# Narrow expert groups without unsplit units: fifteen subtractions on GpSimd, and gate and up weights in 4-KB runs

## The chip, the cores and the metric

The kernel runs on one core of a Trainium2 chip. The metric is device time in microseconds (us) of one execution, the median of several; lower is better. Five engines work side by side, each through its own list of instructions in order, and wait for one another only through semaphores: TensorE (PE, with its weight load PEld shown apart), VectorE (DVE), ScalarE (ACT), GpSimd (POOL) and SyncE (SP, which here only issues the loads of weights).

## What is computed

One encoder layer on 256 tokens of width 2048, in float32: a normalised input projection, a long-convolution mixer and a spatial gating unit, their gated sum projected back, and then a mixture of experts. Only the last part is touched:

```
p_grp = softmax(h @ w_rg + b_rg);  grp = argmax(p_grp)          # one of 4 groups per token
top-2 of the 4 experts inside that group, comb = their weights
act = silu(h @ w_gate[e]) * (h @ w_up[e])                       # 2048 -> 512, 16 experts
out = sum over e of (act * comb[e]) @ w_down[e]                 # 512 -> 2048
```

All 16 experts' weights (16 x 3 x 4 MB) are read once.

## The kernel before, in words

**Units.** All weights stream through SBUF in units of 512 KB: a tile of 128 partitions x 2 x 512 floats. SP loads a unit into one of 16 slots (`raw`, slots 0 to 7, and `raw_more`, slots 8 to 15) in runs of 2 KB, each a row of 512 floats. Float32 products are made from two reduced-precision parts, so a unit is split: ACT copies it, rounded, to `w_hi` (line 420), DVE subtracts, `w_lo = raw - w_hi` (line 791), each into a ring of four slots (`SPLIT = 4`). PE multiplies the unit's two 128-row blocks: features by `w_hi` (line 1843), in wide groups also the features' low part by `w_hi` (line 1845), and features by `w_lo` (line 1848).

**Groups.** The experts run in four groups of four, p = 0 to 3. A group is 96 units: each expert has 8 gate units, 8 up units and 8 down units; the down units of expert e come behind the gate and up units of expert e + 1 (`GATE_AT`, `DOWN_AT`). `KINDS = [3, 2, 3, 2]`: groups 0 and 2 are wide (up to 128 tokens, three products, six matmuls a unit), groups 1 and 3 are narrow (up to 64 tokens; the high and low parts of their features lie side by side in the 128 columns, so two products, four matmuls a unit, give all).

**Unsplit units.** In the narrow groups two of every eight gate or up units, numbers 5 and 6 (`WHOLE`, `NATIVE`), are not split. PE multiplies them straight out of `raw` as full float32 (line 1837: two matmuls, recorded as four), with a float32 copy of the features, `x_whole`, that ACT makes when the features are gathered (line 645). That is 16 units of a group's 96; neither ACT nor DVE sees them.

**Gather.** Ahead of each group PE collects the group's tokens by a matmul of the token rows `wide_t` with a permutation `perm` (line 1804): 16 blocks of 128 neighbouring columns of the width.

**What sets the order.** Each engine's list is written out by hand: a loop over the units, with hooks behind fixed unit numbers for the steps between (silu and product, the transposes of the activations at line 1887, gather and scatter). ACT splits unit u only when PE is done with unit u - 4; SP loads unit u only when unit u - 16 has been subtracted (`lo_done`) or, if it was unsplit, multiplied (`unit_done`). POOL computes five small powers for the norms (line 394) and nothing else.

Of the kernel before, what the change touches and what calls it, by code (L numbers as in the profile page):

```python
# [26 lines left out]
F32 = mybir.dt.float32  # L27
F32R = mybir.dt.float32r
# [42 lines left out]
AHEAD = [sum(len(n) for n in NATIVE[:p]) for p in range(GROUPS + 1)]  # L71
FOLDED = [PER * KINDS[:p].count(2) for p in range(GROUPS)]
GENERAL = GROUPS

# [8 lines left out]
def whole_units(p):

    return NATIVE[p] if p < GROUPS else []


def split_of(p, u):

    return u - sum(1 for n in whole_units(p) if n < u)  # L90


def slot_user(p, u):

    k = split_of(p, u) - SPLIT
    if k < 0:
        return k
    return next(w for w in range(u) if w not in whole_units(p) and split_of(p, w) == k)


def build(nc, x, w_in, w_hy_out, w_sg_out, w_out, w_gate, w_up, w_down, b_in, filt_w3, hy_skip,
# [4 lines left out]
    with ctx:  # L106
# [6 lines left out]
        def region(name, words, *layouts):  # L113
# [12 lines left out]
        (mid_lo,), (x_whole,) = region(  # L126
            "region_m", CT * L,
            [("mid_lo", [P, CT * L], F32R)],
            [("x_whole", [P, UK * max(len(WHOLE), 1), HALF], F32)])
# [137 lines left out]
        def _(sp):  # L267
# [6 lines left out]

            def load_m(i8, p, u, src):

                if u - RAW_M in whole_units(p):
                    sp.wait_ge(unit_done, 8 * i8 + (u - RAW_M + 1))
                else:
                    sp.wait_ge(lo_done, split_count(i8, p, u - RAW_M))  # L280
# [118 lines left out]
        def _(act):  # L399
# [14 lines left out]
            def splits_m(i8, i, p, lo_, hi_, hooks={}):  # L414

                for u in range(lo_, hi_):
                    if u not in whole_units(p):
                        act.wait_ge(ld[u % RAW_M], loaded_m(i, u))
                        act.wait_ge(unit_done, 8 * i8 + (slot_user(p, u) + 1))
                        nc.scalar.activation(w_hi[:, split_of(p, u) % SPLIT], slot_m(u), ACT.Copy).then_inc(hi_done, 1)  # L420
                    for f in hooks.get(u, ()):
                        f()

# [213 lines left out]
            def gather_evac(n, q, src, kind):  # L637

                act.wait_ge(S["ga_mm"], 4 * n + q + 1)
                if kind == 2:  # L640
                    got = bank[:, src].rearrange("p (k s) -> p k s", k=4)
                    for kk in range(4):
                        k = 4 * q + kk
# [127 lines left out]
        def _(dve):  # L771
# [13 lines left out]
            def splits_m(i8, p, lo_, hi_, hooks={}):  # L785

                for u in range(lo_, hi_):
                    if u not in whole_units(p):
                        dve.wait_ge(hi_done, split_count(i8, p, u))
                        s = split_of(p, u) % SPLIT  # L790
# [665 lines left out]
        def _(pe):  # L1456
# [341 lines left out]
            def gather(n, q, dst, kind):  # L1798

                n = HALF if kind == 2 else CAP  # L1800
                for kk in range(4):
                    k = 4 * q + kk
                    for b in range(TB):
                        last = mm(bank[:, dst, kk * CAP:kk * CAP + n], wide_t[:, b, k * P:(k + 1) * P],  # L1804
                                  perm[:, b, 0:n], start=b == 0, stop=b == TB - 1)
                last.then_inc(S["ga_mm"], 1)

# [15 lines left out]
            def group(i8, i, p, first, last):  # L1823
# [5 lines left out]
                def products(u0, n, hi, lo, dst, start, stop, k0=0):  # L1829

                    for u in range(u0, u0 + n):
                        ks = [(j, k0 + UK * (u - u0) + j) for j in range(UK)]
                        opens, closes = start and u == u0, stop and u == u0 + n - 1
                        if u in whole_units(p):
                            pe.wait_ge(ld[u % RAW_M], loaded_m(i, u))
                            for j, k in ks:
                                last = mm(bank[0:HALF, dst], x_whole[:, k - UK * WHOLE[0]], slot_m(u)[:, j],  # L1837
                                          start=False, stop=False)
                        else:
                            s = split_of(p, u) % SPLIT  # L1840
                            pe.wait_ge(hi_done, split_count(i8, p, u))
                            for j, k in ks:
                                mm(bank[:, dst], hi[:, k], w_hi[:, s, j], start=opens and j == 0, stop=False)  # L1843
                                if kind == 3:
                                    mm(bank[:, dst], lo[:, k], w_hi[:, s, j], start=False, stop=False)  # L1845
                            pe.wait_ge(lo_done, split_count(i8, p, u))
                            for j, k in ks:
                                last = mm(bank[:, dst], hi[:, k], w_lo[:, s, j], start=False,  # L1848
                                          stop=closes and j == UK - 1)
# [207 lines left out]
```

## Time and profile before

| | us |
|---|---|
| median of 3 runs (1250.56 to 1251.48) | 1250.78 |
| the profiled execution, its own time | 1250.74 |
| its span in the trace | 1248.9 |
| first expert unit on PE | 682.7 |
| stretch of group 1 (narrow) taken below | 825 to 955 |
| stretch of group 2 (wide) | 955 to 1099 |
| stretch of group 3 (narrow) | 1099 to 1226 |
| tail behind the last subtraction | 1226 to 1248.9 |

Times in the trace count from the span's start. The profiled execution lies 0.04 us from the median, and 1.84 us of it lie outside the span, so what the span gains or loses is read as the change of the median. Two neighbouring instructions of DVE or ACT overlap by some 0.08 us in the records, so a row's duration is longer than the pitch at which they follow each other. PE's busy time includes modelled ends and says little on how well it is fed.

### The profile page before, as it was taken

How to read it: one execution, taken by the hardware profiler on the slowest of the kernel's cores; microseconds unless marked ns; L12 is line 12 of the kernel's file. 1: busy time of each engine (PE TensorE's matmuls, PEld its weight loads, DVE VectorE, ACT ScalarE, POOL GpSimd, SP SyncE). 2: the span in 40 equal slices, each digit the busy share in tenths (PEclk: the TensorE clock that was granted, in tenths of full speed). 3: DMA queues.
4: the chain of work that ended last, by engine and by line, in shares of the span. 5: the costliest groups of instructions: out<-in, count | busy, mean ns of one | idle time of the engine just before them, and what ended most of it. 6: DMA issues, size and time to landing. Idle time of an engine off the chain costs nothing.

```text
span 1248.9 us, 15743 instructions
## 1 busy us (share of the span) xinstructions
PE 1212.9 (97%) x5430; PEld 943.3 (76%) x5430; DVE 923.0 (74%) x1056; ACT 704.9 (56%) x806; POOL 5.6 (0%) x10
## 2 busy tenths in 40 slices
PE   7999999999999999999999999999999999999994
PEld 6788888767877788888888778875668888866563
DVE  4657767568868765556545999787889999787876
ACT  4654454543433344444435877675777777666765
POOL 0000000000000000000000000000000000000000
PEclk9999999999999999999999999999999999999998
DMA  9586665654454476677555999979999999899992
GB/s 327 189 294 177 195 174 165 216 153 146 146 180 143 143 222 192 200 253 250 187 170 195 356 333 386 373 274 359 386 387 387 387 385 381 314 322 356 386 387 80
DMA packets 169997, 329.54 MB, mean 264 GB/s; under 512 B 11484, under 2 KB 12221, under 8 KB 169410
## 3 DMA queue, kind: packets, MB, share of 16 engines
q1 hardware_dynamic: 164704, 319.85, 74.4%
q10 hardware_dynamic: 5218, 8.74, 2.1%
q8 instruction: 40, 0.66, 0.2%
q14 instruction: 35, 0.29, 0.1%
HBM read 326.46 MB, written 2.10 MB: 263 GB/s over the span
## 4 chain that ended last, share of the span: by engine, by line
PE 87%; DVE 9%; ACT 2%; issue 1%; DMA 0%; DVEq 0%; ACTq 0%
PE bank L1470 15%; PE bank L1471 15%; PE bank L1477 15%; PE bank L1848 10%; PE bank L1843 10%; DVE w_lo L791 5%; PE bank L1845 5%; PE bank L1837 5%; PE bank L1596 2%; PE bank L1804 2%; ACT w_hi L420 1%; PE bank L1614 1%; PE bank L1887 1%; PE bank L1588 1%; PE bank L1818 1%
## 5 line engine op out<-in xcount | busy, mean ns | idle before, releaser
L780 DVE TENSOR_TENSOR w_lo<-raw,w_hi 128x1024 fp32r<-128x1024 f32 x212 | 257.2, 1223 | 178.6 <-ACT w_hi L406 176.6
L406 ACT ACTIVATE w_hi<-raw 128x1024 fp32r<-128x1024 f32 x212 | 223.5, 1058 | 256.6 <-PE bank L1477 256.3
L1470 PE MATMUL bank<-w_hi,feat_hi 128*128 128x512 f32 x632 | 254.5, 403 | 2.5 <-ACT w_hi L406 2.5
L1471 PE MATMUL bank<-w_hi,feat_lo 128*128 128x512 f32 x632 | 247.2, 391 | 0.0
L791 DVE TENSOR_TENSOR w_lo<-raw_more,w_hi 128x1024 fp32r<-128x1024 f32 x176 | 210.3, 1221 | 34.1 <-ACT w_hi L420 28.2
L791 DVE TENSOR_TENSOR w_lo<-raw,w_hi 128x1024 fp32r<-128x1024 f32 x172 | 205.1, 1221 | 30.3 <-ACT w_hi L420 23.7
L420 ACT ACTIVATE w_hi<-raw_more 128x1024 fp32r<-128x1024 f32 x176 | 182.3, 1056 | 69.1 <-PE bank L1848 67.4
L420 ACT ACTIVATE w_hi<-raw 128x1024 fp32r<-128x1024 f32 x172 | 178.7, 1057 | 63.2 <-PE bank L1848 62.0
L1477 PE MATMUL bank<-w_lo,feat_hi 128*128 128x512 f32 x632 | 169.8, 391 | 0.0
L1843 PE MATMUL bank<-w_hi,mid_hi 128*128 128x512 f32 x448 | 162.7, 398 | 0.0
L1848 PE MATMUL bank<-w_lo,mid_hi 128*128 128x512 f32 x448 | 142.0, 398 | 3.3 <-DVE w_lo L791 3.3
L1470 PEld LDWEIGHTS bank<-w_hi,feat_hi 128*128 128x128 f32 x632 | 119.3, 189 | 30.0 <-issue 3.6
L1471 PEld LDWEIGHTS bank<-w_hi,feat_lo 128*128 128x128 f32 x632 | 119.3, 189 | 26.6 <-issue 2.9
L1477 PEld LDWEIGHTS bank<-w_lo,feat_hi 128*128 128x128 f32 x632 | 119.2, 189 | 25.1
L1848 PEld LDWEIGHTS bank<-w_lo,mid_hi 128*128 128x128 f32 x448 | 81.6, 188 | 30.7 <-DVE w_lo L791 14.9
L1843 PEld LDWEIGHTS bank<-w_hi,mid_hi 128*128 128x128 f32 x448 | 82.5, 188 | 27.7 <-issue 6.8
L1845 PE MATMUL bank<-w_hi,mid_lo 128*128 128x512 f32 x256 | 99.8, 390 | 0.0
L1843 PE MATMUL bank<-w_hi,act_hi 128*128 128x512 f32 x256 | 92.0, 400 | 0.6 <-DVE act_hi L1374 0.6
L1848 PE MATMUL bank<-w_lo,act_hi 128*128 128x512 f32 x256 | 81.5, 400 | 1.1 <-DVE w_lo L791 1.1
L1848 PEld LDWEIGHTS bank<-w_lo,act_hi 128*128 128x128 f32 x256 | 46.9, 189 | 17.2 <-DVE w_lo L791 8.3
L1843 PEld LDWEIGHTS bank<-w_hi,act_hi 128*128 128x128 f32 x256 | 48.1, 190 | 10.6 <-DVE act_hi L1374 1.1
L1845 PEld LDWEIGHTS bank<-w_hi,mid_lo 128*128 128x128 f32 x256 | 48.1, 188 | 9.8
(260 smaller groups left out, 1212.9 us busy)
## 6 DMA issues: line engine op xcount, KB each, us to landing
raw<-in_w_in SPq DMA_DIRECT2D x144, 512.0 KB, 4.3
raw<-in_w_gate SPq DMA_DIRECT2D x96, 512.0 KB, 6.9
raw_more<-in_w_up SPq DMA_DIRECT2D x96, 512.0 KB, 6.3
raw<-in_w_down SPq DMA_DIRECT2D x64, 512.0 KB, 7.5
raw_more<-in_w_down SPq DMA_DIRECT2D x64, 512.0 KB, 8.7
raw<-in_w_out SPq DMA_DIRECT2D x32, 512.0 KB, 4.5
raw_more<-in_w_gate SPq DMA_DIRECT2D x32, 512.0 KB, 6.7
raw<-in_w_up SPq DMA_DIRECT2D x32, 512.0 KB, 7.3
```

The lines of the kernel that those rows point to most:

```text
L406: nc.scalar.activation(w_hi[:, u % SPLIT], raw[:, u % RAW], ACT.Copy).then_inc(hi_done, 1)
L420: nc.scalar.activation(w_hi[:, split_of(p, u) % SPLIT], slot_m(u), ACT.Copy).then_inc(hi_done, 1)
L780: V.tensor_tensor(w_lo[:, u % SPLIT], slot(u), w_hi[:, u % SPLIT], ALU.subtract).then_inc(lo_done, 1)
L791: V.tensor_tensor(w_lo[:, s], slot_m(u), w_hi[:, s], ALU.subtract).then_inc(lo_done, 1)
L1470: mm(acc[b], hi[:, k, cols], w_hi[:, s, j], start=first and j == 0, stop=False)
L1471: mm(acc[b], lo[:, k, cols], w_hi[:, s, j], start=False, stop=False)
L1477: last = mm(acc[b], hi[:, k, cols], w_lo[:, s, j], start=False, stop=final and j == UK - 1)
L1596: last = mm(bank[:, 4 + 2 * f + b], dft_f[:, b, f * P:(f + 1) * P], rhs[b], start=True, stop=True)
L1837: last = mm(bank[0:HALF, dst], x_whole[:, k - UK * WHOLE[0]], slot_m(u)[:, j], start=False, stop=False)
L1843: mm(bank[:, dst], hi[:, k], w_hi[:, s, j], start=opens and j == 0, stop=False)
L1845: mm(bank[:, dst], lo[:, k], w_hi[:, s, j], start=False, stop=False)
L1848: last = mm(bank[:, dst], hi[:, k], w_lo[:, s, j], start=False, stop=closes and j == UK - 1)
```

## The change

Three things change, all of them in the narrow groups.

1. No unit is unsplit any more: `WHOLE`, `NATIVE`, `x_whole` and the matmuls of line 1837 go. ACT and PE treat all 96 units alike, and the rings' numbering becomes `u % SPLIT`.
2. Of every eight gate or up units, numbers 1 and 5 have their subtraction on POOL (`POOLED_IN_EIGHT`); the group's unit 1 is left out, since only units from 4 on may be pooled, so it is 15 a group and 30 in all. A new semaphore `lo_pooled` counts them: PE waits on it ahead of these units' `w_lo` products, SP ahead of the load 16 units later.
3. Gate and up units of the narrow groups are loaded with two neighbouring rows on each partition, one run of 4 KB instead of two of 2 KB. Row 2p + j of a unit then lies on partition p, and the gather of a narrow group takes every second column (`chunk`), so that features and weights agree. Down units are loaded as before.

```diff
-WHOLE = [5, 6]
-NATIVE = [[GATE_AT[e] + 8 * h + u for e in range(PER) for h in range(2) for u in WHOLE] if kind == 2 else []
-          for kind in KINDS]
+POOLED_IN_EIGHT = [1, 5]
+POOLED = [[GATE_AT[e] + 8 * h + u for e in range(PER) for h in range(2) for u in POOLED_IN_EIGHT if GATE_AT[e] + 8 * h + u >= SPLIT]
+          if kind == 2 else [] for kind in KINDS]
+def chunk(k, kind):
+    if kind == 2:
+        u, j = k // UK, k % UK
+        return slice(u * UK * P + j, (u + 1) * UK * P, UK)
+    return slice(k * P, (k + 1) * P)
...
+                            if kind_of(p) == 2:
+                                src = block_.rearrange("e (p j) n -> p (e j) n", j=UK)
+                            else:
+                                src = block_.rearrange("e (j p) n -> p (e j) n", p=P)
...
+                if n == 4:
+                    for p in range(GROUPS):
+                        for u in pooled(p):
+                            pool.wait_ge(hi_done, 8 * (M8 + 12 * p) + u + 1)
+                            pool.tensor_tensor(w_lo[:, u % SPLIT], slot_m(u), w_hi[:, u % SPLIT],
+                                               ALU.subtract).then_inc(lo_pooled, 1)
...
-                        if k // UK in WHOLE:
-                            nc.scalar.activation(x_whole[:, UK * WHOLE.index(k // UK) + k % UK], got[:, kk, 0:HALF],
-                                                 ACT.Copy)
...
-                    if u not in whole_units(p):
+                    if u not in pooled(p):
...
-                        if u in whole_units(p):
-                            pe.wait_ge(ld[u % RAW_M], loaded_m(i, u))
-                            for j, k in ks:
-                                last = mm(bank[0:HALF, dst], x_whole[:, k - UK * WHOLE[0]], slot_m(u)[:, j],
-                                          start=False, stop=False)
+                        if u in pooled(p):
+                            pe.wait_ge(lo_pooled, pooled_count(p, u))
                         else:
+                            pe.wait_ge(lo_done, lo_count(i8, p, u))
```

PE in group 1, expert 1's up units, each row with what it waits for. Before, units 28 (split), 29 and 30 (unsplit):

```order
L1843 MATMUL bank<-w_hi,mid_hi 128x512 [waits hi_done]
L1843 MATMUL bank<-w_hi,mid_hi 128x512
L1848 MATMUL bank<-w_lo,mid_hi 128x512 [waits lo_done]
L1848 MATMUL bank<-w_lo,mid_hi 128x512
L1837 MATMUL bank<-raw_more,x_whole 64x512 [waits weights_loaded_13]
L1837 MATMUL bank<-raw_more,x_whole 64x512
L1837 MATMUL bank<-raw_more,x_whole 64x512 [waits weights_loaded_14]
```

The same place in the changed kernel, units 29 (pooled) and 30 (here and below the line numbers are those of the changed file):

```order
L1845 MATMUL bank<-w_hi,mid_hi 128x512 [waits hi_done]
L1845 MATMUL bank<-w_hi,mid_hi 128x512
L1853 MATMUL bank<-w_lo,mid_hi 128x512 [waits lo_pooled]
L1853 MATMUL bank<-w_lo,mid_hi 128x512
L1845 MATMUL bank<-w_hi,mid_hi 128x512 [waits hi_done]
L1845 MATMUL bank<-w_hi,mid_hi 128x512
L1853 MATMUL bank<-w_lo,mid_hi 128x512 [waits lo_done]
```

The full-precision matmuls, which waited for a load only, are replaced by split products, and one unit in four of those waits for POOL.

POOL's list before, from its memset for the norms to its last power (`rstd` is the norms' factor):

```order
L389 MEMSET minus_half 128x2
L394 ISA
L394 TENSOR_TENSOR rstd<-var,minus_half 128x2 [waits var_ready,half_in]
L394 TENSOR_TENSOR rstd<-var,minus_half 128x2 [waits var_ready]
L394 TENSOR_TENSOR rstd<-var,minus_half 128x1 [waits var_ready] x2
L394 TENSOR_TENSOR rstd<-var,minus_half 128x2 [waits var_ready]
```

POOL's list in the changed kernel, from the third power into group 1:

```order
L408 TENSOR_TENSOR rstd<-var,minus_half 128x1 [waits var_ready] x2
L405 TENSOR_TENSOR w_lo<-raw,w_hi 128x1024 [waits hi_done]
L405 TENSOR_TENSOR w_lo<-raw_more,w_hi 128x1024 [waits hi_done] x2
L405 TENSOR_TENSOR w_lo<-raw,w_hi 128x1024 [waits hi_done] x2
L405 TENSOR_TENSOR w_lo<-raw_more,w_hi 128x1024 [waits hi_done] x4
L405 TENSOR_TENSOR w_lo<-raw,w_hi 128x1024 [waits hi_done] x4
L405 TENSOR_TENSOR w_lo<-raw_more,w_hi 128x1024 [waits hi_done] x2
```

The subtractions of 128x1024 stand between the norms' powers, 15 for each narrow group, each behind ACT's split of the same unit.

## Rows read from the trace of the kernel before

**Rows 1.** The chain that ended last: shares by engine, by line.

```profile
PE 87%; DVE 9%; ACT 2%; issue 1%; DMA 0%; DVEq 0%; ACTq 0%
PE bank L1470 15%; PE bank L1471 15%; PE bank L1477 15%; PE bank L1848 10%; PE bank L1843 10%; DVE w_lo L791 5%; PE bank L1845 5%; PE bank L1837 5%; PE bank L1596 2%; PE bank L1804 2%; ACT w_hi L420 1%; PE bank L1614 1%; PE bank L1887 1%; PE bank L1588 1%; PE bank L1818 1%
```

**Rows 2.** Stretches: length, busy us (instructions) by engine, clock, DMA share, GB/s.

```profile
825.00:955.00 130.00, 128.73 (x540) 84.56 (x540) 107.21 (x112) 88.94 (x101) 0.00 (x0) 1.00 1.01 366
955.00:1099.00 144.00, 143.10 (x670) 118.43 (x670) 129.62 (x125) 107.96 (x118) 0.00 (x0) 1.00 1.01 367
1099.00:1226.00 127.00, 122.43 (x474) 76.63 (x472) 105.50 (x105) 87.40 (x99) 0.00 (x0) 1.00 0.94 344
...
920.00:960.00 40.00, 40.00 (x216) 31.79 (x215) 32.40 (x37) 28.86 (x37) 0.00 (x0) 1.00 1.05 387
```

**Rows 3.** Waits in group 3, 1099 to 1226: us in total, times, longest.

```profile
ACT w_hi L420 <- PE bank L1848: 34.4, 19, 5.4
DVE w_lo L791 <- ACT w_hi L420: 22.2, 16, 2.5
...
ACT w_hi L420 <- DMA raw_more<-in_w_up: 0.2, 1, 0.2
```

**Rows 4.** Groups of instructions, DVE and ACT in group 3: busy us, mean ns, idle before.

```profile
L791 DVE TENSOR_TENSOR w_lo<-raw_more,w_hi 128x1024 fp32r<-128x1024 f32 x41 | 48.3, 1220 | 13.1 <-ACT w_hi L420 13.1
L791 DVE TENSOR_TENSOR w_lo<-raw,w_hi 128x1024 fp32r<-128x1024 f32 x40 | 46.9, 1219 | 9.1 <-ACT w_hi L420 9.1
...
L420 ACT ACTIVATE w_hi<-raw_more 128x1024 fp32r<-128x1024 f32 x41 | 41.7, 1052 | 19.4 <-PE bank L1848 18.5 <-DMA raw_more<-in_w_up 0.2
```

**Rows 5.** PE in order of time, group 3: start, length, line, shapes, number.

```profile
1162.04 3.65 PE L1837 MATMUL bank<-raw_more,x_whole 128*64 128x512 f32 x8
1165.62 0.73 PE L1843 MATMUL bank<-w_hi,mid_hi 128*128 128x512 f32 x2
...
1169.37 0.62 PE L1843 MATMUL bank<-w_hi,mid_hi 128*128 128x512 f32 x2
...
1170.28 0.62 PE L1843 MATMUL bank<-w_hi,mid_hi 128*128 128x512 f32 x2
```

**Rows 6.** DVE in order of time, group 3, down units of expert 1.

```profile
1155.57 6.90 DVE L791 TENSOR_TENSOR w_lo<-raw_more,w_hi 128x1024 fp32r<-128x1024 f32 x6
```

**Rows 7.** POOL in order of time: all five powers of the norms.

```profile
38.76 1.53 POOL L394 TENSOR_TENSOR rstd<-var,minus_half 128x2 f32<-128x2 f32 x1 [37.91 <-DVE var L797]
...
115.74 1.60 POOL L394 TENSOR_TENSOR rstd<-var,minus_half 128x2 f32<-128x2 f32 x1 [75.45 <-DVE var L846]
...
665.98 0.55 POOL L394 TENSOR_TENSOR rstd<-var,minus_half 128x1 f32<-128x1 f32 x1 [548.64 <-DVE var L1116]
...
673.76 0.55 POOL L394 TENSOR_TENSOR rstd<-var,minus_half 128x1 f32<-128x1 f32 x1 [7.24 <-DVE var L1116]
...
1239.52 1.07 POOL L394 TENSOR_TENSOR rstd<-var,minus_half 128x2 f32<-128x2 f32 x1 [565.21 <-DVE var L797]
```

**Rows 8.** DVE in order of time, beside or behind these five powers.

```profile
38.51 2.35 DVE L780 TENSOR_TENSOR w_lo<-raw,w_hi 128x1024 fp32r<-128x1024 f32 x2
...
115.57 2.35 DVE L780 TENSOR_TENSOR w_lo<-raw,w_hi 128x1024 fp32r<-128x1024 f32 x2
...
666.58 1.22 DVE L780 TENSOR_TENSOR w_lo<-raw,w_hi 128x1024 fp32r<-128x1024 f32 x1
...
674.42 1.22 DVE L780 TENSOR_TENSOR w_lo<-raw,w_hi 128x1024 fp32r<-128x1024 f32 x1
...
1239.35 1.29 DVE L1334 TENSOR_TENSOR wide<-x_tok,gl_row 128x512 f32<-128x512 f32 x2
```

**Rows 9.** Two of DVE's lines: duration in ns, minimum, median, maximum.

```profile
L1142 DVE TENSOR_TENSOR oh<-oh,rank x2: 164/164/164, 669.2 to 676.6; 128x4 f32<-128x4 f32 x2
...
L1334 DVE TENSOR_TENSOR wide<-x_tok,gl_row x2: 685/686/686, 1239.3 to 1240.0; 128x512 f32<-128x512 f32 x2
```

**Rows 10.** Groups of instructions: the narrow groups' gather on PE.

```profile
L1804 PE MATMUL bank<-perm,wide 128*128 128x64 f32 x128 | 15.1, 271 | 0.0
```

More of the change, by code:

```diff
@@ L67 @@
 KINDS = [3, 2, 3, 2]
-WHOLE = [5, 6]
-NATIVE = [[GATE_AT[e] + 8 * h + u for e in range(PER) for h in range(2) for u in WHOLE] if kind == 2 else []
-          for kind in KINDS]
-AHEAD = [sum(len(n) for n in NATIVE[:p]) for p in range(GROUPS + 1)]
+POOLED_IN_EIGHT = [1, 5]
+POOLED = [[GATE_AT[e] + 8 * h + u for e in range(PER) for h in range(2) for u in POOLED_IN_EIGHT if GATE_AT[e] + 8 * h + u >= SPLIT]
+          if kind == 2 else [] for kind in KINDS]
+AHEAD = [sum(len(n) for n in POOLED[:p]) for p in range(GROUPS + 1)]
 FOLDED = [PER * KINDS[:p].count(2) for p in range(GROUPS)]
@@ L80, in static_le, with kind_of, pooled, pooled_count @@
     return isinstance(value, int) and value <= bound
[L83 to L98, printed above, removed]
+def kind_of(p):
+    return KINDS[p] if p < GROUPS else 3
+def chunk(k, kind):
[3 more added lines that the diff above has]
+    return slice(k * P, (k + 1) * P)
+def pooled(p):
+    return POOLED[p] if p < GROUPS else []
+def pooled_count(p, u):
+    return AHEAD[p] + sum(1 for n in pooled(p) if n <= u)
+def lo_count(i8, p, u):
+    return 8 * i8 + u + 1 - pooled_count(p, u)
 def build(nc, x, w_in, w_hy_out, w_sg_out, w_out, w_gate, w_up, w_down, b_in, filt_w3, hy_skip,
@@ L125, in build @@
         mid_hi = sb("mid_hi", [P, CT * L], F32R)
[L126 to L129, printed above, removed]
+        mid_lo = sb("mid_lo", [P, CT * L], F32R)
         (feat_hi, feat_lo), (raw_more,) = region(
@@ L198, in build @@
         ld = [sem(f"weights_loaded_{i}") for i in range(RAW_M)]
-        hi_done, lo_done, unit_done = sem("hi_done"), sem("lo_done"), sem("unit_done")
+        hi_done, lo_done, unit_done, lo_pooled = sem("hi_done"), sem("lo_done"), sem("unit_done"), sem("lo_pooled")
         x_in = [sem(f"x_in_{c}") for c in range(D // N)]
@@ L275, in load_m @@
             def load_m(i8, p, u, src):
-                if u - RAW_M in whole_units(p):
-                    sp.wait_ge(unit_done, 8 * i8 + (u - RAW_M + 1))
+                if u >= RAW_M and u - RAW_M in pooled(p):
+                    sp.wait_ge(lo_pooled, pooled_count(p, u - RAW_M))
+                elif u >= RAW_M:
+                    sp.wait_ge(lo_done, lo_count(i8, p, u - RAW_M))
                 else:
-                    sp.wait_ge(lo_done, split_count(i8, p, u - RAW_M))
+                    sp.wait_ge(lo_done, 8 * i8 - (RAW_M - 1) + u - AHEAD[p])
                 if u < RAW:
@@ L416, in splits_m @@
                 for u in range(lo_, hi_):
-                    if u not in whole_units(p):
-                        act.wait_ge(ld[u % RAW_M], loaded_m(i, u))
-                        act.wait_ge(unit_done, 8 * i8 + (slot_user(p, u) + 1))
-                        nc.scalar.activation(w_hi[:, split_of(p, u) % SPLIT], slot_m(u), ACT.Copy).then_inc(hi_done, 1)
+                    act.wait_ge(ld[u % RAW_M], loaded_m(i, u))
+                    act.wait_ge(unit_done, 8 * i8 + (u - SPLIT + 1))
+                    nc.scalar.activation(w_hi[:, u % SPLIT], slot_m(u), ACT.Copy).then_inc(hi_done, 1)
                     for f in hooks.get(u, ()):
@@ L641, in gather_evac @@
                     got = bank[:, src].rearrange("p (k s) -> p k s", k=4)
-                    for kk in range(4):
-                        k = 4 * q + kk
-                        if k // UK in WHOLE:
-                            nc.scalar.activation(x_whole[:, UK * WHOLE.index(k // UK) + k % UK], got[:, kk, 0:HALF],
-                                                 ACT.Copy)
                     nc.scalar.activation(xg_hi[:, 4 * q:4 * q + 4, 0:HALF], got[:, :, 0:HALF],
@@ L787, in splits_m @@
                 for u in range(lo_, hi_):
-                    if u not in whole_units(p):
-                        dve.wait_ge(hi_done, split_count(i8, p, u))
-                        s = split_of(p, u) % SPLIT
+                    if u not in pooled(p):
+                        dve.wait_ge(hi_done, 8 * i8 + u + 1)
+                        s = u % SPLIT
                         V.tensor_tensor(w_lo[:, s], slot_m(u), w_hi[:, s], ALU.subtract).then_inc(lo_done, 1)
@@ L1803, in gather @@
                     for b in range(TB):
-                        last = mm(bank[:, dst, kk * CAP:kk * CAP + n], wide_t[:, b, k * P:(k + 1) * P],
+                        last = mm(bank[:, dst, kk * CAP:kk * CAP + n], wide_t[:, b, chunk(k, kind)],
                                   perm[:, b, 0:n], start=b == 0, stop=b == TB - 1)
@@ L1833, in products @@
                         opens, closes = start and u == u0, stop and u == u0 + n - 1
-                        if u in whole_units(p):
-                            pe.wait_ge(ld[u % RAW_M], loaded_m(i, u))
-                            for j, k in ks:
-                                last = mm(bank[0:HALF, dst], x_whole[:, k - UK * WHOLE[0]], slot_m(u)[:, j],
-                                          start=False, stop=False)
-                        else:
[L1840 to L1849, printed above, removed]
+                        s = u % SPLIT
+                        pe.wait_ge(hi_done, 8 * i8 + u + 1)
+                        for j, k in ks:
+                            mm(bank[:, dst], hi[:, k], w_hi[:, s, j], start=opens and j == 0, stop=False)
+                            if kind == 3:
+                                mm(bank[:, dst], lo[:, k], w_hi[:, s, j], start=False, stop=False)
+                        if u in pooled(p):
+                            pe.wait_ge(lo_pooled, pooled_count(p, u))
+                        else:
+                            pe.wait_ge(lo_done, lo_count(i8, p, u))
+                        for j, k in ks:
+                            last = mm(bank[:, dst], hi[:, k], w_lo[:, s, j], start=False,
+                                      stop=closes and j == UK - 1)
                         last.then_inc(unit_done, 1)
```

5 lines of the change are left out of this document (1 added, 4 removed).

## The prediction

> **What bounds the kernel now.** I read the chain of work that ended last first [rows 1]. It runs over PE for 87%; of the narrow groups it holds PE's unsplit matmuls (line 1837, 5%), their split products and DVE's subtractions (line 791, 5%), and no DMA. Then I cut the experts into stretches [rows 2]: the narrow groups take 130 and 127 us, the wide one between them 144. In the wide group PE is busy for 143.1 of 144 us, and nothing of the change touches it, so all that follows is about 130 + 127 us. There no engine is busy throughout by its own work: DVE 107.2 and 105.5 us, ACT 88.9 and 87.4. The waits of group 3 [rows 3] say how they hold each other: ACT waits 34.4 us for PE to give back a ring slot, DVE waits 22.2 us for ACT, and for a load of weights ACT waits 0.2 us in all. So the loads are not what ends last, though in parts of the group they run at their steady 387 GB/s [rows 2]; over the two stretches it is 366 and 344.
>
> The order of time shows why. Two unsplit units keep PE from 1162.04 to 1165.62, 3.58 us or 1.79 each; a split unit follows the one before it after 0.91 us (1169.37 to 1170.28) [rows 5]. So eight gate or up units cost PE 6 x 0.91 + 3.58 = 9.04 us, 1.13 each, and meanwhile ACT and DVE run four units ahead and stop. In the down units DVE is the pace: six subtractions in 6.90 us, so (6.90 - 1.22)/5 = 1.14 us each [rows 4, 6], against PE's 0.91. The narrow groups are a balance of PE and DVE at about 1.14 us a unit, plus the steps between.
>
> **The change part by part.** *Unsplit units go.* PE saves 16 x (1.79 - 0.91) = 14.1 us a group. ACT takes 16 more splits; even at their full recorded length of 1.05 us [rows 4], 17 us, it stands at some 106 and 104 us, inside either stretch. DVE takes 81 subtractions for 80, +1.1 us a group. The copies into x_whole fall away, on ACT, which waits anyway: nothing. So PE is no longer what holds the gate and up units, and the question is what DVE and POOL do.
>
> *Fifteen subtractions a group on POOL.* The trace has no such instruction; it has five powers on 1 or 2 elements a partition, and these tell one thing clearly [rows 7, 8]. Where no DVE instruction with two operands in SBUF runs beside it, a power takes 0.55 us (at 665.98 and 673.76; DVE's subtractions there start behind it). The other three took 1.53, 1.60 and 1.07 us, and each began while such a DVE instruction was under way. The first began at 38.76, DVE's subtraction ran from 38.51 for 1.22 to 39.73, and the power ended at 40.29: 0.56 behind it. The second: subtraction to 115.57 + 1.22 = 116.79, power to 117.34, 0.55 behind. The third: line 1334's first instruction to 1239.35 + 0.69 = 1240.04 [rows 9], power to 1240.59, 0.55 behind. Three times out of three POOL waited for the end of DVE's instruction and then took its usual 0.55 us. So the two share something, and POOL cannot read while DVE reads two operands. In the pairs of rows 8 DVE itself was not late (two in 2.35 us, its usual pitch), but POOL read only two elements there. That DVE has to stand still while POOL reads 1024 elements is therefore my inference, not shown; I take it, because what keeps POOL out of DVE's instruction would keep DVE out of POOL's.
>
> The Trainium skill's page "SBUF — State Buffer", section "Who interferes with whom", says the same in general: a DVE instruction with two SBUF inputs contends with a GpSimd instruction that reads SBUF, and whichever came second waits for the whole of the other. The trace agrees on POOL's side, with the 0.55 us behind DVE's end; no row shows DVE's side.
>
> How long is POOL's subtraction, h? From below by DVE's own for the same shape, 1.22 us [rows 4]. From above by the ratio of the smallest instructions: POOL's 0.55 against DVE's 0.164 for 128x4 [rows 7, 9], 3.35 times, so 1.22 x 3.35 = 4.1 us. These are far apart; POOL is slower for small work by a factor that holds a power and a fixed part, so I take the geometric middle, 2.2 us. The skill's "GPSIMD Engine Reference", section "Performance versus the Vector engine", gives 4497 ns for an addition of 2048 float32 a partition; half of it is an estimate of 2.25 us, and with that the sum below would be 1276.1.
>
> If DVE and POOL take turns, the narrow stretch is their work added up: group 1: 107.2 + 1.1 + 15 x 2.2 = 141.3 us for 130, +11.3; group 3: 105.5 + 1.1 + 33 = 139.6 for 127, +12.6. Together +23.9. Two things I leave out, since they pull against each other: of DVE's work some runs beside POOL (its steps with one operand in PSUM), and some of DVE's 22 us of waits stays (for ACT at the products of silu). Behind POOL's wait for DVE nothing else is queued on POOL; behind DVE's standing still its later subtractions and the experts' products are queued, and for both PE waits, at lo_done and now at lo_pooled.
>
> *Runs of 4 KB.* Nothing, since loads end last for 0.2 us only [rows 3], and a longer group asks for less still. SP's waits move from unit_done to lo_pooled and lo_done; the 16 slots of lead cover them. *Strided gather:* the two narrow gathers have 15.1 us of matmuls [rows 10], and no row has a strided weight load; between nothing and a doubling, +15.1. I take nothing: PE has 14 us a group to spare, and that covers 7.6 a group.
>
> Sum against the profiled execution, 1250.74 + 23.9 = **1274.6 us**; the median lies 0.04 us from it.
>
> **The rivals.**
>
> *POOL free beside DVE* (the other side, faster). If POOL's wait costs nothing and DVE never stands, DVE needs 108.3 and 106.6 us, and then the loads end last. At 387 GB/s the bytes of the stretches take 130 x 366/387 = 122.9 us and 127 x 344/387 = 112.9, so -7.1 and -14.1: 1229.5. If 4-KB runs raise the rate, DVE's 108.3 and 106.6 are the floor, -42: 1208.6; no row shows a stream of such runs, and I stay near 1229.5. For it: PE and DVE both lose work. Against: three powers that waited. It decides from h < 1.4: at 15 x 1.4 = 21 us even taking turns just fits into 130 and 127.
>
> *One-sided wait.* POOL waits for DVE, but DVE doesn't stand for POOL. Then the ring of four decides: PE's two w_lo matmuls 0.46 (half of 0.91), ACT's split 1.05, on average half a subtraction of waiting 0.6, POOL 2.2: 4.3 us for four units, 1.08 each against 1.13 now. Over 64 gate and up units -3.2 us a group: 1244. For it: DVE's pitch in rows 8. Against: those reads were of two elements.
>
> *Slower still.* h at 4.1: 15 x 1.9 more in each group, 1274.6 + 57 = 1332; also if DVE, always ready, lets POOL in late and PE stands at lo_pooled.
>
> That the 4-KB runs bring no rate would change nothing in the forecast, and is the value taken in the first rival.
>
> **How the numbers follow.** Forecast (turns, h from 1.7 to 2.8) 0.55: its own range, by the same sum, is 1260 to 1293. POOL free 0.20, one-sided wait 0.13, slower still 0.12. The range for 8 in 10 must reach to the first rival: from 1228, which leaves out about half of that case's chance (those with a gain in rate), to 1298, which leaves out most of the slower one. Below 0.2% (2.5 us) a measurement of this kernel can't tell a change from none. Faster: 0.20 and 0.08 of the one-sided case, 0.28; within 0.2%: 0.05, from the edges of the one-sided case and of the forecast; slower: 0.67.
>
> **What would show it.** Right: POOL's rows of 128x1024 end behind DVE's, DVE's subtractions beside them last well over 1.22 us or start late, PE's waits in the narrow groups name lo_pooled's subtraction or DVE's, and the stretches of groups 1 and 3 grow to about 140 us with the wide one at 144. Wrong: DVE's subtractions stay at 1.22 us in rows that overlap POOL's, DMA ends the waits of ACT, and the stretches shrink to 113 to 123 us. h is read from the start-to-end of a POOL row with no DVE subtraction beside it. What would overturn the sum without touching the mechanism is h far from 2.2, at 30 us for each us of it, or a gather that costs.

## The result and the profile after

The changed kernel takes **1286.81 us** (median of 4 runs, 1279.74 to 1287.61) for 1251.07 of the kernel before: 1.0273 times as long, 95% interval 1.0255 to 1.029. The profiled execution took 1287.61 us, its span is 1285.8. The forecast was 1274.6: slower by 23.9 us, where 36 came.

The stretches answer to [rows 2]: group 1, the wide group 2, group 3.

```profile
825.00:973.00 148.00, 126.09 (x546) 93.42 (x545) 126.20 (x113) 106.90 (x119) 47.32 (x15) 0.94 0.94 339
973.00:1117.00 144.00, 143.11 (x668) 118.58 (x668) 129.27 (x126) 107.19 (x113) 0.00 (x0) 1.00 0.98 351
1117.00:1262.00 145.00, 120.13 (x473) 85.09 (x471) 126.99 (x105) 104.74 (x114) 43.77 (x15) 0.93 0.83 299
```

Columns as there; the column behind ACT's (106.90) is POOL's. The whole loss is in the two narrow groups: 130 became 148 and 127 became 145; the wide group is where it was. DVE has 113 instructions for 112 in group 1, but 126.2 us of busy time for 107.2: it is credited with time in which it stands. And a new thing stands in the clock's column, 0.94 and 0.93 for 1.00.

The chain that ended last has POOL in it, and PE's share fell from 87% [rows 1]:

```profile
PE 79%; DVE 14%; ACT 3%; issue 2%; POOL 2%; DMA 0%; DVEq 0%; ACTq 0%
```

The waits of group 3, 1117 to 1262, answer to [rows 3]:

```profile
ACT w_hi L433 <- PE bank L1853: 37.0, 33, 5.0
...
DVE w_lo L799 <- ACT w_hi L433: 19.2, 14, 6.4
...
PE bank L1853 <- POOL w_lo L405: 10.6, 7, 4.4
PE bank L1853 <- DVE w_lo L799: 6.4, 8, 2.1
```

PE now waits for POOL's and DVE's subtractions. But DVE still waits 19 us for ACT, ACT waits 37 us for PE: a circle, in which each stands in turn, and not a DVE that never rests. No DMA is among the waits.

POOL's subtractions, in ns minimum, median and maximum, and DVE's in group 3 beside them, for 1220 and 1219 ns in [rows 4]:

```profile
L405 POOL TENSOR_TENSOR w_lo<-raw_more,w_hi x16: 2372/2406/6995, 837.8 to 1236.8; 128x1024 fp32r<-128x1024 f32 x16
L405 POOL TENSOR_TENSOR w_lo<-raw,w_hi x14: 2373/2465/6987, 832.7 to 1222.6; 128x1024 fp32r<-128x1024 f32 x14
```

```profile
L799 DVE TENSOR_TENSOR w_lo<-raw,w_hi 128x1024 fp32r<-128x1024 f32 x41 | 60.7, 1528 | 2.5 <-ACT w_hi L433 2.4
L799 DVE TENSOR_TENSOR w_lo<-raw_more,w_hi 128x1024 fp32r<-128x1024 f32 x41 | 56.1, 1406 | 16.8 <-ACT w_hi L433 16.7
```

So h, POOL's subtraction where nothing holds it up, is 2.37 to 2.4 us; and some take 7.0. Two places in group 1 show both kinds. POOL in order of time:

```profile
832.67 3.14 POOL L405 TENSOR_TENSOR w_lo<-raw,w_hi 128x1024 fp32r<-128x1024 f32 x1 [158.04 <-ACT w_hi L433]
...
872.58 2.38 POOL L405 TENSOR_TENSOR w_lo<-raw_more,w_hi 128x1024 fp32r<-128x1024 f32 x1 [4.56 <-ACT w_hi L433]
887.00 7.00 POOL L405 TENSOR_TENSOR w_lo<-raw_more,w_hi 128x1024 fp32r<-128x1024 f32 x1 [12.04 <-ACT w_hi L433]
```

and DVE at 832 and at 887:

```profile
831.19 6.83 DVE L799 TENSOR_TENSOR w_lo<-raw,w_hi 128x1024 fp32r<-128x1024 f32 x4
```

```profile
887.17 4.62 DVE L799 TENSOR_TENSOR w_lo<-raw_more,w_hi 128x1024 fp32r<-128x1024 f32 x4
898.16 2.93 DVE L799 TENSOR_TENSOR w_lo<-raw_more,w_hi 128x1024 fp32r<-128x1024 f32 x2 [6.37 <-ACT w_hi L433]
```

At 832 the two take **turns**: DVE's four subtractions need 6.83 us where four need 4.62, so DVE stood 2.2 us for POOL's 2.4. At 887 it is a **late entry**: DVE had four ready, ran them at its usual pitch to 891.79, and POOL ended 2.2 us behind, at 894.00. This is unit 41 (units are counted from the group's first gate unit), the first on POOL behind eight down units, in which DVE had fallen behind ACT. Only when the ring of four was full behind POOL's unit did DVE run dry and POOL get in. PE stood at w_lo meanwhile, and was slower afterwards:

```profile
889.02 0.62 PE L1845 MATMUL bank<-w_hi,mid_hi 128*128 128x512 f32 x2
894.05 1.22 PE L1853 MATMUL bank<-w_lo,mid_hi 128*128 128x512 f32 x2 [4.41 <-POOL w_lo L405]
895.07 1.05 PE L1845 MATMUL bank<-w_hi,mid_hi 128*128 128x512 f32 x2
```

```profile
885.00:889.00 4.00, 4.00 (x15) 2.50 (x15) 4.00 (x4) 3.78 (x4) 2.00 (x1) 1.00 1.03 420
889.00:897.00 8.00, 3.59 (x10) 2.56 (x9) 2.80 (x3) 2.31 (x3) 5.49 (x2) 0.75 0.77 275
897.00:905.00 8.00, 8.00 (x38) 6.75 (x38) 5.86 (x4) 6.02 (x6) 4.34 (x2) 0.82 0.98 356
```

The granted clock was 1.00 up to 889, 0.75 in the eight microseconds with the stop, 0.82 in the next eight though PE was busy throughout, and 1.00 again from 905. Of the four rows at units 41 and 65, three took 7.0 us and one 3.6 (from 1216.91, in group 3). ACT's rows beside the first and beside that one show what parts them:

```profile
884.73 5.61 ACT L433 ACTIVATE w_hi<-raw_more 128x1024 fp32r<-128x1024 f32 x5 [0.73 <-PE bank L1853]
...
1217.17 3.06 ACT L433 ACTIVATE w_hi<-raw 128x1024 fp32r<-128x1024 f32 x3 [0.34 <-PE bank L1853]
```

At 887 ACT splits unit after unit, and DVE's next one is ready some 0.2 us before DVE can start it. At 1217 ACT had waited 0.34 us for PE; its split ended at 1218.23, just when DVE could have started the next subtraction, and there POOL got in. It is so in all twenty late entries of the changed kernel and of runs 3, 4, 6 and 9 below: in the sixteen long ones ACT's split is done at least 0.2 us ahead of DVE's next start, in the four short ones less than 0.1 us.

### The profile page after: what moved, and what is told of

It is laid out like the page before. It is cut to its first block, busy times and chain, and to the rows that moved or that the text cites. A ratio compares the mean times of both kernels' runs of the same rounds, so it can differ in the third digit from the quotient of the medians.

```text
span 1285.8 us, 15831 instructions
## 1 busy us (share of the span) xinstructions
PE 1208.8 (94%) x5430; PEld 961.7 (75%) x5430; DVE 962.6 (75%) x1058; ACT 738.4 (57%) x830; POOL 96.7 (8%) x40
## 4 chain that ended last, share of the span: by engine, by line
PE 79%; DVE 14%; ACT 3%; issue 2%; POOL 2%; DMA 0%; DVEq 0%; ACTq 0%
PE bank L1478 14%; PE bank L1479 14%; PE bank L1485 14%; DVE w_lo L799 10%; PE bank L1853 9%; PE bank L1845 9%; PE bank L1847 5%; ACT w_hi L433 2%; PE bank L1604 2%; POOL w_lo L405 2%; PE bank L1812 2%; PE bank L1892 1%; PE bank L1622 1%; PE bank L1596 1%; PE bank L1826 1%
## 5 line engine op out<-in xcount | busy, mean ns | idle before, releaser
L788 DVE TENSOR_TENSOR w_lo<-raw,w_hi 128x1024 fp32r<-128x1024 f32 x212 | 257.2, 1223 | 178.6 <-ACT w_hi L420 176.6
L420 ACT ACTIVATE w_hi<-raw 128x1024 fp32r<-128x1024 f32 x212 | 223.5, 1059 | 256.5 <-PE bank L1485 256.2
L799 DVE TENSOR_TENSOR w_lo<-raw_more,w_hi 128x1024 fp32r<-128x1024 f32 x176 | 225.9, 1310 | 37.7 <-ACT w_hi L433 31.6
L433 ACT ACTIVATE w_hi<-raw_more 128x1024 fp32r<-128x1024 f32 x192 | 200.3, 1058 | 83.9 <-PE bank L1853 82.6
L799 DVE TENSOR_TENSOR w_lo<-raw,w_hi 128x1024 fp32r<-128x1024 f32 x174 | 228.8, 1345 | 23.7 <-ACT w_hi L433 17.0
L433 ACT ACTIVATE w_hi<-raw 128x1024 fp32r<-128x1024 f32 x188 | 196.3, 1058 | 55.5 <-PE bank L1853 53.9
L1853 PE MATMUL bank<-w_lo,mid_hi 128*128 128x512 f32 x512 | 171.9, 418 | 34.1 <-POOL w_lo L405 24.4
L1845 PE MATMUL bank<-w_hi,mid_hi 128*128 128x512 f32 x512 | 188.1, 409 | 0.0
L1853 PEld LDWEIGHTS bank<-w_lo,mid_hi 128*128 128x128 f32 x512 | 97.0, 198 | 72.1 <-POOL w_lo L405 30.4
L1845 PEld LDWEIGHTS bank<-w_hi,mid_hi 128*128 128x128 f32 x512 | 100.3, 197 | 22.0 <-issue 0.3
L405 POOL TENSOR_TENSOR w_lo<-raw,w_hi 128x1024 fp32r<-128x1024 f32 x14 | 42.6, 3045 | 389.7 <-ACT w_hi L433 389.7
L408 POOL TENSOR_TENSOR rstd<-var,minus_half 128x2 f32<-128x2 f32 (+1 forms) x5 | 5.3, 1061 | 706.7 <-DVE var L1124 555.9
```

What stands on the lines that cost most here:

```text
L405: pool.tensor_tensor(w_lo[:, u % SPLIT], slot_m(u), w_hi[:, u % SPLIT], ALU.subtract).then_inc(lo_pooled, 1)
L420: nc.scalar.activation(w_hi[:, u % SPLIT], raw[:, u % RAW], ACT.Copy).then_inc(hi_done, 1)
L433: nc.scalar.activation(w_hi[:, u % SPLIT], slot_m(u), ACT.Copy).then_inc(hi_done, 1)
L788: V.tensor_tensor(w_lo[:, u % SPLIT], slot(u), w_hi[:, u % SPLIT], ALU.subtract).then_inc(lo_done, 1)
```

## The experiments

**The theory:** POOL's reading of SBUF and DVE's subtractions exclude each other; twenty-six ordinary turns make most of the 36 us, four late entries the rest. **The rivals:** the loss comes with the unsplit units' going or with the gather; POOL is merely slow; POOL contends whatever it does.

**1. Nothing on POOL.**

```diff
-POOLED_IN_EIGHT = [1, 5]
+POOLED_IN_EIGHT = []
```

> The changed kernel with the fifteen subtractions of a narrow group back on DVE; no unsplit units, runs of 4 KB and strided gather stay. Theory (POOL's subtractions are what costs: each takes 2.4 us in which DVE stands, where DVE itself needs 1.14, and two of each group get in 7.0 us late): 15 x 1.26 = 19 us and 2 x 4.4 us go from each group of 145 to 148 us, though DVE's own work, 107.2 + 16 x 1.14 = 125 us in group 1, is a floor: the narrow stretches come to about 125 to 130 us and the time to 1245 to 1255. Rival (POOL is harmless and the growth is from dropping the unsplit units, from the clock, or from DVE's 22 us of waits for ACT, which stay): 125 + 22 = 147 us a group, 1285 or more.

1250.99 us, ratio 1.0 (0.999 to 1.0009). The narrow stretches and DVE's wait in the first:

```profile
826.00:956.00 130.00, 122.18 (x544) 86.81 (x543) 125.28 (x128) 106.34 (x118) 0.00 (x0) 1.00 1.01 376
...
1101.00:1226.00 125.00, 114.78 (x471) 77.83 (x469) 121.42 (x120) 103.53 (x113) 0.00 (x0) 1.00 0.92 344
```

```profile
DVE w_lo L799 <- ACT w_hi L433: 5.8, 10, 1.5
```

All 36 us come with POOL. And with no unsplit unit DVE is the bound: busy 125.3 of 130 us, its waits for ACT down to 5.8 (and 4.7 in group 3, for 22.2 in [rows 3]). PE's gain of the unsplit units is real, and DVE's sixteen added subtractions take it back to the microsecond.

**2. Only the runs of 4 KB and their gather, in the kernel before.**

```diff
+                            if kind_of(p) == 2:
+                                src = block_.rearrange("e (p j) n -> p (e j) n", j=UK)
...
-                        last = mm(bank[:, dst, kk * CAP:kk * CAP + n], wide_t[:, b, k * P:(k + 1) * P],
+                        last = mm(bank[:, dst, kk * CAP:kk * CAP + n], wide_t[:, b, chunk(k, kind)],
```

> The kernel before with one part of the change: gate and up weights of the narrow groups in runs of 4 KB, and the gather that goes with them. Theory (loads end last for 0.2 us only, and PE has room for the gather): no change, 1250 to 1252, the narrow stretches at 130 and 127 us. Rival 1 (a strided gather costs up to 7.5 us a group): up to 1266, and the gather's line takes more than 15.1 us. Rival 2 (the loads do hold something up): faster, by up to 7 and 14 us, 1230.

1252.08 us, 1.001 (1.0 to 1.0019). The gather's group, for 15.1 us and 271 ns in [rows 10]:

```profile
L1820 PE MATMUL bank<-perm,wide 128*128 128x64 f32 x128 | 15.9, 277 | 0.0
```

The strided gather costs 0.8 us for both groups together, and the runs bring nothing.

**3. The changed kernel without them.**

```diff
-    if kind == 2:
-        u, j = k // UK, k % UK
-        return slice(u * UK * P + j, (u + 1) * UK * P, UK)
     return slice(k * P, (k + 1) * P)
...
-    if kind_of(p) == 2:
-        src = block_.rearrange("e (p j) n -> p (e j) n", j=UK)
```

> The changed kernel with runs of 2 KB and the plain gather; POOL keeps its fifteen subtractions. Theory: the same time as the changed kernel, 1285 to 1288, since neither the runs nor the gather lie on the path. Rival (part of the 36 us comes from the strided gather): 1270 to 1280. Rival (the 4-KB runs hide part of a larger loss): over 1290.

1283.85 us, 1.0267 (1.0244 to 1.0291), not to be told from the changed kernel's 1.0273. Runs and gather are out of the matter.

**4. Eight units of a group on POOL.**

```diff
-POOLED_IN_EIGHT = [1, 5]
+POOLED_IN_EIGHT = [5]
```

> The changed kernel with eight subtractions a narrow group on POOL, the sixth unit of each eight, and the other seven back on DVE. The two late entries of each group (7.0 us) sat on units that DVE now has. Theory (turns): 8 x 1.26 = 10 us a group above the kernel with none on POOL, so about half of the growth, 1262 to 1272; POOL's rows 2.4 to 3.1 us and none of 7. Rival (the cost sits in the late entries and the clock that falls after them, not in the turns): within 5 us of the kernel with none on POOL. Rival (POOL shares the work without loss): faster than with none, by 8 x 1.14 = 9 us a group.

1285.29 us, 1.0283 (1.0266 to 1.0301): eight cost as much as fifteen, and no expectation had that. The trace tells why; POOL behind the down units:

```profile
887.39 6.99 POOL L405 TENSOR_TENSOR w_lo<-raw_more,w_hi 128x1024 fp32r<-128x1024 f32 x1 [16.58 <-ACT w_hi L433]
...
923.59 6.99 POOL L405 TENSOR_TENSOR w_lo<-raw,w_hi 128x1024 fp32r<-128x1024 f32 x1 [16.98 <-ACT w_hi L433]
```

The late entries had not gone with units 41 and 65; they moved to 45 and 69, now the first on POOL behind down units. So the place makes them, not the unit. The next two runs part the prices.

**5. Seven early units on POOL, and 6. only units 41 and 65.**

```diff
-POOLED_IN_EIGHT = [1, 5]
-POOLED = [[GATE_AT[e] + 8 * h + u for e in range(PER) for h in range(2) for u in POOLED_IN_EIGHT if GATE_AT[e] + 8 * h + u >= SPLIT]
-          if kind == 2 else [] for kind in KINDS]
+POOLED = [[5, 9, 13, 17, 21, 25, 29] if kind == 2 else [] for kind in KINDS]
```

with `[41, 65]` in place of the list in run 6.

> The changed kernel with POOL's subtractions at units 5, 9, 13, 17, 21, 25 and 29 of a narrow group only, all of them ahead of the first down units, where no entry of POOL was late; the other eight are back on DVE. Theory (a late entry costs some 5 us, an ordinary turn some 0.6): by the changed kernel's own starts up to unit 40, 6.0 and 8.0 us behind the kernel with none on POOL, 1251 + 14 = 1265 us. Rival (each turn costs its full 2.4 - 1.14 = 1.26 us): 1251 + 14 x 1.26 = 1269. Rival (any use of POOL costs the group as much as eight did): 1280 or more. No POOL row over 3.2 us, granted clock back at 1.00 in both narrow stretches.

> The changed kernel with POOL's subtractions at units 41 and 65 of a narrow group only, the two that got in 7.0 us late. Theory (late entry: POOL gets in only when DVE has nothing ready, and DVE runs dry only when the ring of four is full behind POOL's own unit): both rows take 7.0 us, PE stands some 4.4 us at each, and the time is 1251 + 4 x 5 = 1271 us. Rival (they were late because of the turns before them): rows of 2.4 to 3.2 us and 1251 + 4 x 1.26 = 1256.

Run 5: 1263.04 us, 1.0089 (1.0072 to 1.0106). Over run 1 that is 12.05 us for 14 turns, **0.86 us each**. The granted clock did not come back to 1.00, it was 0.97 and 0.96 in the narrow stretches, and POOL's longest row is 3.35 us. Run 6: 1266.41 us, 1.0115 (1.0097 to 1.0133), 15.4 us for four entries, **3.9 us each** where the expectation had 5, with nothing on POOL ahead of them:

```profile
L403 POOL TENSOR_TENSOR w_lo<-raw_more,w_hi x2: 6990/6990/6991, 881.8 to 1167.0; 128x1024 fp32r<-128x1024 f32 x2
L403 POOL TENSOR_TENSOR w_lo<-raw,w_hi x2: 3622/5304/6987, 917.8 to 1201.5; 128x1024 fp32r<-128x1024 f32 x2
```

Three rows of 7.0 us and one of 3.6, as in the changed kernel. With these prices run 4 should have 12 x 0.86 + 4 x 3.9 = 25.9 us and has 34.3. Part of that is in the average: by the starts of DVE's subtractions run 6's three rows of 7.0 us cost 5.8, 4.8 and 4.7 us and the one of 3.6 cost 1.0, and run 4's four are all of 7.0. At 5.1 us each it should have 30.7; the rest stays open. The changed kernel should have 26 x 0.86 + 15.4 = 37.8 and has 36.

**7. DVE yields.** Behind units 41 and 65 DVE waits for POOL's subtraction.

```diff
                         V.tensor_tensor(w_lo[:, s], slot_m(u), w_hi[:, s], ALU.subtract).then_inc(lo_done, 1)
+                    elif u in (41, 65):
+                        dve.wait_ge(lo_pooled, pooled_count(p, u))
```

> The changed kernel with one wait more: behind units 41 and 65 DVE waits for POOL's subtraction before it takes the next unit's. Theory (POOL gets in only where DVE pauses): POOL's rows there shrink from 7.0 to 2.4 us plus what is left of the DVE instruction under way, PE's waits of 4.4 us go, and some 4 x 4 us come back: 1270 us; the granted clock of the narrow stretches rises. Rival (the 7.0 us are POOL's own, or come of something else than DVE's queue): rows stay at 7.0 us and the wait costs DVE more, 1290 to 1300.

1281.07 us, 1.0239 (1.0222 to 1.0256). The narrow stretches, and POOL at unit 41:

```profile
824.50:968.40 143.90, 122.90 (x544) 90.13 (x543) 128.44 (x113) 106.77 (x118) 40.45 (x15) 0.98 0.96 347
...
1113.00:1254.00 141.00, 118.62 (x472) 83.03 (x470) 124.63 (x104) 104.37 (x114) 40.76 (x15) 0.95 0.85 306
```

```profile
886.23 3.63 POOL L405 TENSOR_TENSOR w_lo<-raw_more,w_hi 128x1024 fp32r<-128x1024 f32 x1 [12.04 <-ACT w_hi L433]
```

An added wait makes the kernel 5.7 us faster by the medians. The two intervals just touch, and one of the changed kernel's four executions, 1279.74 us, is as fast as run 7's, so the size of this gain is the least certain of these prices. All four rows are now 3.6 us, since POOL waits for one DVE instruction and no longer for four. So DVE's queue makes the 7.0 us. But 5.7 came back where 16 were expected. The starts of DVE's subtractions in group 1, in us behind that of unit 0, show where the rest is:

| unit | run 1 | run 5 | run 6 | run 7 | changed |
|---|---|---|---|---|---|
| 40 | 54.56 | 60.83 | 54.57 | 60.48 | 60.59 |
| 64 | 84.74 | 90.98 | 90.54 | 93.85 | 97.01 |
| 88 | 117.08 | 123.30 | 127.64 | 130.95 | 134.60 |

From unit 40 to 64 run 6, with one late entry, loses 5.8 us on run 1; the changed kernel, with the late entry and three turns more, loses 6.2: the turns behind a late entry are nearly free. A likely reason, not tried by itself, is that PE, stopped and at its lower clock, is behind there anyway. Run 7 loses 3.2 there for four turns. From 64 to 88 the three lose 4.8, 5.2 and 4.8, and in group 3 from 40 to 64 4.7, 6.0 and 4.8. So four turns cost nearly as much as one late entry, and the late entry had covered the turns behind it, which come into view when it goes.

**8. POOL only writes.**

```diff
-    pool.tensor_tensor(w_lo[:, u % SPLIT], slot_m(u), w_hi[:, u % SPLIT],
-                       ALU.subtract).then_inc(lo_pooled, 1)
+    pool.memset(w_lo[:, u % SPLIT].bitcast(F32), 0.0).then_inc(lo_pooled, 1)
```

> The changed kernel with POOL's fifteen subtractions replaced by POOL filling the same w_lo tile with zeros: the same tile written, at the same places and with the same waits, but nothing read from SBUF (the low halves of these units are left out of the product). Theory (what contends is POOL's reading): DVE's subtractions beside it stay at 1.22 us, POOL's rows are not held up, and the time is what the prediction gave for POOL free beside DVE, 1209 to 1235. Rival (any access of POOL to SBUF takes turns with DVE): DVE's rows beside it are longer, rows of several us at units 41 and 65, 1260 to 1287.

1233.85 us, 0.9858 (0.9839 to 0.9878). POOL's group, and DVE's two:

```profile
L405 POOL MEMSET w_lo<- x30: 951/954/958, 833.2 to 1185.6; 128x1024 f32 x30
```

```profile
L798 DVE TENSOR_TENSOR w_lo<-raw_more,w_hi 128x1024 fp32r<-128x1024 f32 x176 | 210.7, 1221 | 24.6 <-ACT w_hi L432 18.4
L798 DVE TENSOR_TENSOR w_lo<-raw,w_hi 128x1024 fp32r<-128x1024 f32 x174 | 207.7, 1221 | 21.2 <-ACT w_hi L432 14.4
```

POOL's writing disturbs neither engine: POOL's thirty rows lie within 7 ns, at units 41 and 65 too, and DVE's subtractions keep 1221 ns. Two things changed at once, though, the reading and the length. The next two runs separate them.

**9. POOL reads one tile.**

```diff
+    pool.tensor_copy(w_lo[:, u % SPLIT], w_hi[:, u % SPLIT]).then_inc(lo_pooled, 1)
```

> The changed kernel with POOL's fifteen subtractions replaced by copies of w_hi into w_lo: the same tile written, and one tile of SBUF read where the subtraction reads two (the low halves of these units are left out; the high halves are multiplied twice). Theory (what contends is POOL's reading, of any operand): DVE's subtractions beside a copy last longer than 1.22 us or start behind its end, POOL is let in late at units 41 and 65, and the time is 1250 to 1285, by the copy's length. Rival (it takes two operands on both sides): POOL's rows are not held up at units 41 and 65, DVE's stay at 1.22 us, and the time is that of the kernel in which POOL only writes, 1234.

1252.78 us, 1.0023 (1.0009 to 1.0037). POOL and DVE at units 5 and 41 of group 1:

```profile
832.33 1.78 POOL L405 CAST w_lo<-w_hi 128x1024 fp32r<-128x1024 f32 x1 [158.04 <-ACT w_hi L432]
...
878.57 5.70 POOL L405 CAST w_lo<-w_hi 128x1024 fp32r<-128x1024 f32 x1 [12.16 <-ACT w_hi L432]
886.28 1.04 POOL L405 CAST w_lo<-w_hi 128x1024 fp32r<-128x1024 f32 x1 [2.00 <-ACT w_hi L432]
```

```profile
830.86 5.46 DVE L798 TENSOR_TENSOR w_lo<-raw,w_hi 128x1024 fp32r<-128x1024 f32 x4
...
878.75 4.62 DVE L798 TENSOR_TENSOR w_lo<-raw_more,w_hi 128x1024 fp32r<-128x1024 f32 x4
```

Alone the copy takes 1.04 us, hardly longer than the fill, but it is let in late (5.70) and DVE stands for it (5.46 for 4.62). Reading one tile in place of none costs 18.9 us: reading is what contends, and one operand is enough.

**10. POOL writes three times,** waiting for each fill before the next.

```diff
+    for _ in range(2):
+        pool.memset(w_lo[:, u % SPLIT].bitcast(F32), 0.0).then_inc(zeroed, 1)
+        nz += 1
+        pool.wait_ge(zeroed, nz)
+    pool.memset(w_lo[:, u % SPLIT].bitcast(F32), 0.0).then_inc(lo_pooled, 1)
```

> The kernel in which POOL only writes, with each fill made three times, one behind the other: POOL's unit then takes some 3.0 us, longer than its subtraction of 2.4, and still reads nothing (the low halves of these units are left out). Theory (contention, not slowness, is what costs): DVE's subtractions stay at 1.22 us; the ring of four then holds PE's matmuls of 0.46, ACT's split of 1.05 and POOL's 3.0, 4.5 us for four units or 1.13 each, no more than the kernel before needs: 1234 to 1251. Rival (POOL's slowness costs, since PE waits for its unit): 1270 or more.

1249.43 us, 0.9991 (0.9979 to 1.0002). One unit, in order of time:

```profile
832.14 1.97 POOL L407 MEMSET w_lo<- 128x1024 f32 x2 [157.97 <-ACT w_hi L437]
834.17 0.95 POOL L410 MEMSET w_lo<- 128x1024 f32 x1
```

With 2.98 us a unit POOL is slower here than in the changed kernel, and the kernel is 37.4 us faster. Slowness has a price of its own: against run 8 it is 15.6 us, in PE's waits for POOL (10.6 us in group 1, none in run 8), while DVE's subtractions keep their 1221 ns. So slowness alone would eat the whole gain, but contention makes the loss.

**11. and 12. One unsplit unit in eight,** with runs of 4 KB and without, and no POOL.

```diff
-WHOLE = [5, 6]
+WHOLE = [5]
```

> The kernel before with one unsplit unit in eight (the sixth) instead of two, and runs of 4 KB with their gather; GpSimd is not used. Two unsplit units and none gave the same time, 1251; by rows, eight units cost PE 8 x 0.91 + w x 0.88 us and DVE (8 - w) x 1.14 us for w unsplit ones: 9.0 and 6.8 at w = 2, 7.3 and 9.1 at w = 0, 8.2 and 8.0 at w = 1. Theory (the time goes by the longer of the two in each eight): 0.9 us less for each of eight eights, 7 us a narrow group, 1237. Rival (loads then end last, or PE and DVE can't both be kept full): 1245 to 1251.

> The same with runs of 2 KB and the plain gather, that is the kernel before with one unsplit unit in eight and nothing else. Theory (loads don't end last at 123 and 118 us a narrow group): as the one with runs of 4 KB, 1237. Rival (at 387 GB/s the bytes of group 1's stretch take 123 us, so the loads now end last): 2 to 6 us more than with runs of 4 KB.

**1241.8 us, 0.9926 (0.9909 to 0.9943), and 1240.97 us, 0.9924 (0.9907 to 0.9941)**: both beat the kernel before and the changed one, by 10 us of the 14 expected, and the runs make no difference. Group 1 of the first:

```profile
826.00:951.00 125.00, 123.08 (x543) 86.37 (x542) 116.32 (x119) 97.04 (x109) 0.00 (x0) 1.00 1.00 376
```

Two unsplit units in eight bind PE (128.7 of 130 us, [rows 2]), none bind DVE (125.3 of 130); one puts PE at 123.1 and DVE at 116.3 of 125.

## Why the prediction was right, and by how much it fell short

- *Loads don't end last; the runs are worth nothing; the gather costs nothing.* Held: 1252.08 alone, 1283.85 without them.
- *Unsplit units go: PE saves 14.1 us a group and is not the bound any more; ACT's 17 us are hidden.* Held, though the 14.1 can be seen only roughly: by busy time, whose ends are modelled, PE has 11.8 and 12.5 us less in run 8, where least holds it up. The step's consequence, DVE at about 125 us if it had to do all subtractions, was not drawn: that kernel stands at 1250.99, so POOL had nothing to beat but DVE's 1.14 us a unit.
- *POOL waits for DVE, and, inferred, DVE for POOL.* Held on both sides: four DVE subtractions 6.83 us for 4.62 beside POOL. Runs 8 and 9 show that POOL's reading makes it, and that one operand is enough. The Trainium skill's page "SBUF — State Buffer", section "Who interferes with whom", says that such a DVE instruction contends with a GpSimd instruction that reads SBUF and not with one that only writes; the runs agree, with 5.46 us for four of DVE's beside a reading one and 1221 ns each beside a writing one.
- *h is 2.2 us.* Mis-sized: 2.4. By the prediction's own formula that is 30 x 0.2 = 6 us more: 107.2 + 1.1 + 36 = 144.3 and 105.5 + 1.1 + 36 = 142.6 us. Run 7, where no entry waits for a whole queue, has 143.9 and 141.0.
- *Left out as cancelling: DVE's waits and its work beside POOL.* By run 7 they do cancel, within 2 us, but that is luck. The sum has DVE never rest; in run 7's group 1 DVE is busy 128.4 us, 108.3 of its own work and 20 standing for POOL, and idle for 15.5 of 143.9. Some 16 of POOL's 36 us thus cost DVE nothing, the idle time makes up for them, and no step of the prediction made the two equal. A turn costs 0.86 us (run 5) where 2.4 - 1.14 = 1.26 would be the full price.
- **The term that was missing** is POOL's own wait for DVE. The prediction's sum holds h and the turns; of the wait it says that "nothing else is queued on POOL" behind it, and gives it no price, as if it were never longer than an instruction. PE is behind it, and it lasts as long as DVE's queue. The prediction had that in its slowest rival ("DVE, always ready, lets POOL in late and PE stands at lo_pooled"), for the whole kernel; it came at the first POOL unit behind the down units, four times, and is worth 5.7 us on top of the turns (run 7 against the changed kernel). The clock, of which the prediction says nothing, is inside these prices: runs 5 to 7 all have less than 1.00 in a narrow group. What it costs by itself no run parts from the stops ahead of it.
- Together: 23.9 + 6 + 5.7 = 35.6, of 36 measured. The last term is itself measured; what is tested is 29.9 against run 7's 29.8, and that closeness rests on the luck above.
- *The rivals.* POOL free beside DVE would have been 1229.5; run 8, the nearest to it, has 1233.85, though not for the reason given: loads end only 1.9 us of ACT's waits in its group 1. One-sided wait was put at 1244; a POOL that is slow and disturbs nobody has 1249.43 (run 10, at 2.98 us a unit).

## What to carry to other kernels

Before a second engine is given part of the first one's work, ask what the two share: here POOL's reading of SBUF, of one tile or of two, stopped DVE's two-operand instructions, so that 2.4 us of help, which saved DVE 1.14, stopped it for 2.2 at 832 and for 1.3 on average (the 20 us of run 7's group 1 over 15 units), and made PE wait besides. Where work can be put into two forms (unsplit on PE, split on DVE), the rows' numbers per eight units show the balance: two and none were equal ends, and the middle, one, brought what the third engine did not. Where a consumer waits for an engine that its neighbour's queue shuts out, a wait that makes the neighbour yield can be a gain (5.7 us here, barely clear of the noise).

## What the runs showed of the hardware

- POOL wasn't let in between DVE's back-to-back instructions where DVE's next one was ready: a subtraction of 2.4 us took 7.0 beside four of DVE (4.62 us) in three of four places, in the changed kernel and in run 6; a copy of 1.04 us took 5.70. In the fourth place, where DVE's next was ready only at the instant, POOL got in behind one instruction (3.6 us).
- POOL's 128x1024 float32 subtraction takes 2.37 us, DVE's 1.22; a copy takes POOL 1.04, a fill 0.95. The Trainium skill's "GPSIMD Engine Reference", section "Performance versus the Vector engine", led to an estimate of 2.25 us for the subtraction; the measured 2.37 decides.
- In the eight microseconds with PE's stop of 4.41 us the granted clock was 0.75 and in the next eight 0.82, with pairs of matmuls at 1.05 us for 0.62; of its two levels, 1.2 and 2.4 GHz, it was thus at the lower for part of both.
